# Odd mixer's end: memory heads taken up without the gain in between, and the output projection walked by halves of its contraction

### What is the reference?

```python
def odd_mixer(hn, positions, w_in, b_gate, ..., g_mh, w_out):
    z = hn @ w_in
    ...
    y_c = latent_attention(q_lat, kv_lat, k_pe, positions, ...)      # 8 heads x 64 columns
    h_m = mlstm_chunkwise(mq, mk, mv, mi + ..., mf + ...)            # 4 heads x 128 columns
    y_d = jax.nn.sigmoid(mo) * rmsnorm(h_m, g_mh).reshape(bsz, seq, MLSTM_HEADS * MLSTM_V)
    return jnp.concatenate([y_c, y_d], axis=-1) @ w_out              # 1024 x 1024

# afterwards: h = h + mix; then h = h + swiglu(rmsnorm(h), w_gate, w_up, w_down)
```

### Which lines change?

The gain of the output gate (`gains`) moves from ahead of the four memory heads' divisions to behind them. The low split of `od_out` piece (0, 3), which stood ahead of them, goes too: the pieces now come in the order (0,0), (0,1), (1,0), (1,1), (0,2), (0,3), (1,2), (1,3), and VectorE makes the low part of (1,1) behind the gain. The low parts of the first half's transposed output are made ahead of memory head 2 and no longer ahead of head 3. TensorE goes over pieces 0 and 1 of both column blocks, then transposes the memory half, then goes over pieces 2 and 3 of both. ScalarE splits (0,2) and (0,3) behind the squares, and VectorE behind the scaled memory output.

```diff
--- before.py
+++ after.py
@@ -89,6 +89,9 @@
 PIECES = []
 for _name, _n, _, _ in ITEMS:
     if _name == "od_up":
+        continue
+    if _name == "od_out":
+        PIECES += [(_name, _i, _j) for _half in range(2) for _i in range(_n) for _j in (2 * _half, 2 * _half + 1)]
         continue
     for _i in range(_n):
         PIECES += [(_name, _i, _j) for _j in range(4)]
@@ -411,9 +414,9 @@
             pe.matmul(out, left[0], right[1], start=False, stop=False)
             return pe.matmul(out, left[0], right[0], start=False, stop=stop)
 
-        def tokens_by_columns(pe, name, i, banks, n=512, rest=None, chunks=None, first=None, rest_at=2):
-
-            for j in range(4):
+        def tokens_by_columns(pe, name, i, banks, n=512, rest=None, chunks=None, first=None, rest_at=2, pieces=range(4)):
+
+            for j in pieces:
                 w = [v.rearrange("p (k n) -> p k n", k=2) for v in halves(pe, name, i, j)]
                 if j == rest_at and rest is not None:
                     rest()
@@ -1866,12 +1869,12 @@
                 for hd in range(HEADS, self.N):
                     copy(hd)
                     if hd == 8:
-                        split_upto(act, split_hi, "od_out", 0, 2, ahead=0)
+                        split_upto(act, split_hi, "od_out", 1, 0, ahead=0)
                     elif hd == 9:
                         odd_in.act_gate(act)
                         odd_out.gate(act)
                     elif hd == 10:
-                        split_upto(act, split_hi, "od_out", 0, 3, ahead=0)
+                        split_upto(act, split_hi, "od_out", 1, 1, ahead=0)
 
             def dve(self, dve, own):
                 def masked(hd):
@@ -1923,7 +1926,7 @@
                 between = {0: lambda: split("od_in", 4, 0), 1: lambda: rows(0), 2: lambda: rows(1), 3: maxima,
                            4: lambda: split("od_in", 4, 1), 5: lambda: split("od_in", 4, 2), 6: lambda: split("od_in", 4, 3),
                            7: lambda: split("od_out", 0, 0), 8: lambda: split("od_out", 0, 1),
-                           10: lambda: (odd_in.dve_gate(dve), split("od_out", 0, 2)), 11: lambda: split("od_out", 0, 3)}
+                           10: lambda: (odd_in.dve_gate(dve), split("od_out", 1, 0))}
                 dve.memset(v_aug[:, :, :, MV:], 1.0).then_inc(self.v_aug_ready, 1)
                 for hd in range(self.N):
                     masked(hd)
@@ -1937,9 +1940,8 @@
                                               ps[:, 6 + t, :].rearrange("p (h d) -> p h d", h=HEADS),
                                               rsum[:, t].unsqueeze(2).to_broadcast([P, HEADS, VD]),
                                               ALU.mult).then_inc(self.y_freed, 1)
-                odd_out.gains(dve, own)
                 for m in range(MH):
-                    if m == 3:
+                    if m == 2:
                         for b in range(2):
                             odd_out.low(dve, b)
                     dve.wait_ge(self.valued, HEADS + m + 1)
@@ -1950,6 +1952,8 @@
                     own(dve.reciprocal(den[:, 0], den[:, 0]))
                     dve.tensor_tensor(y_d[:, :, m, :], num[:, :, 0:MV], den[:, 0].unsqueeze(2).to_broadcast([P, T, MV]),
                                       ALU.mult).then_inc(self.y_freed, 1)
+                odd_out.gains(dve, own)
+                split("od_out", 1, 1)
 
         class OddOut:
             def __init__(self):
@@ -1983,6 +1987,7 @@
                     for t in range(T):
                         act.activation(junk[:, t, m], y_d[:, t, m, :], ACT.Square, scale=float(MV) ** -0.5,
                                        accum_out=ms[:, t * MH + m:t * MH + m + 1]).then_inc(self.tanh, 1)
+                split_upto(act, split_hi, "od_out", 0, 3, ahead=0)
                 for b in range(2, 4):
                     high(b)
                 split_upto(act, split_hi, "od_out", 1, 3)
@@ -2008,7 +2013,7 @@
                 for b in (2, 3):
                     self.low(dve, b)
                 for i in range(2):
-                    split_upto(dve, split_lo, "od_out", i, 3)
+                    split_upto(dve, split_lo, "od_out", i, 3, ahead=2 if i == 0 else BUFFERS - 1)
                     wait_used(dve, "od_out", i, 3)
                     for t in range(T):
                         o = h[:, t, i * 512:(i + 1) * 512]
@@ -2023,16 +2028,18 @@
                 last.then_inc(self.turned, 1)
 
             def pe(self, pe):
-                def rest():
-                    for b in (2, 3):
-                        pe.wait_ge(self.y, b - 1)
-                        self.turn(pe, b)
-                    pe.wait_ge(self.lo, 4)
-
                 pe.wait_ge(self.lo, 2)
                 odd_in.wait_z(pe, 5)
-                for i in range(2):
-                    tokens_by_columns(pe, "od_out", i, (4 + 2 * i, 5 + 2 * i), rest=rest if i == 0 else None)
+                for half in range(2):
+                    for i in range(2):
+                        if half == 0 and i == 1:
+                            pe.wait_ge(odd_attend.y_freed, T + MH)
+                        tokens_by_columns(pe, "od_out", i, (4 + 2 * i, 5 + 2 * i), pieces=(2 * half, 2 * half + 1))
+                    if half == 0:
+                        for b in (2, 3):
+                            pe.wait_ge(self.y, b - 1)
+                            self.turn(pe, b)
+                        pe.wait_ge(self.lo, 4)
 
         ADA_PER_LAYER = ADA_BLOCKS // 2
         ada_steps, ada_parts = sem("ada_steps"), sem("ada_parts")
```

### What did one profiled run look like?

One profiled execution on the slowest core, in us unless ns is written; L12 is line 12 of the kernel. 1 busy time (PEld: TensorE's weight loads), 2 busy tenths in 40 slices (PEclk: granted clock), 3 DMA queues, 4 the chain that ended last, 5 costly groups with the idle time before them and its releaser, 6 DMA issues.

```text
span 1344.6 us, 16265 instructions
## 1 busy us (share of the span) xinstructions
PE 1249.4 (93%) x6228; PEld 869.6 (65%) x6228; DVE 748.8 (56%) x1435; ACT 491.9 (37%) x841; POOL 27.0 (2%) x60
## 2 busy tenths in 40 slices
PE   5998999988989889999997997789999999999995
PEld 5997888876767678888767985554444544445442
DVE  5787777785666668777867997521222222222222
ACT  5444444444565444444446643311111111111112
POOL 0000000000000000000003000000000000000000
PEclk9999999999998899999998998889999999999998
DMA  8467776745231277666532502979999999999993
GB/s 278 149 230 271 250 250 249 251 166 192 83 126 54 103 281 251 250 250 250 188 118 71 188 2 99 372 309 417 407 426 428 430 429 426 430 428 430 428 429 161
DMA packets 116604, 354.66 MB, mean 264 GB/s; under 512 B 8282, under 2 KB 64275, under 8 KB 101170
## 3 DMA queue, kind: packets, MB, share of 16 engines
q1 hardware_dynamic: 110194, 328.48, 62.7%
q0 software_dynamic: 6336, 25.17, 4.7%
HBM read 352.58 MB, written 1.05 MB: 263 GB/s over the span
## 4 chain that ended last, share of the span: by engine, by line
PE 83%; DVE 8%; DMA 3%; ACT 3%; SPq 2%; issue 1%; DVEq 0%; ACTq 0%
PE ps L2657 16%; PE ps L410 14%; PE ps L412 14%; PE ps L411 14%; PE ps L2688 8%; PE ps L2646 4%; PE ps L2154 3%; DMA second_expert<-in_moe_w_up 2%; PE ps L2702 1%; SPq L1095 1%; DMA dense_weights<-in_ev_w_in 1%; PE ps L1004 1%; PE ps L2703 1%; PE ps L875 1%; DVE w_lo L384 1%
## 5 line engine op out<-in xcount | busy, mean ns | idle before, releaser
L384 DVE TENSOR_TENSOR w_lo<-dense_weights,w_hi 128x1024 fp32r<-128x1024 f32 (+1 forms) x228 | 273.4, 1212 | 114.2 <-ACT w_hi L379 113.4
L379 ACT CAST w_hi<-dense_weights 128x1024 fp32r<-128x1024 f32 (+1 forms) x228 | 234.8, 1043 | 249.5 <-PE ps L412 224.1
L410 PE MATMUL ps<-w_hi,xT_lo 128*128 128x512 f32 (+1 forms) x608 | 244.8, 403 | 19.2 <-DVE xT_lo L2305 6.0
L411 PE MATMUL ps<-w_lo,xT_hi 128*128 128x512 f32 (+1 forms) x608 | 238.2, 392 | 0.0
L412 PE MATMUL ps<-w_hi,xT_hi 128*128 128x512 f32 (+1 forms) x608 | 237.9, 391 | 0.0
L410 PEld LDWEIGHTS ps<-w_hi,xT_lo 128*128 128x128 f32 x608 | 116.2, 191 | 48.2 <-issue 14.3
L412 PEld LDWEIGHTS ps<-w_hi,xT_hi 128*128 128x128 f32 x608 | 116.2, 191 | 24.5
L411 PEld LDWEIGHTS ps<-w_lo,xT_hi 128*128 128x128 f32 x608 | 116.5, 192 | 23.4 <-issue 0.7
L2795 DVE TENSOR_TENSOR hnT<-ps,g_bc 128x512 f32<-128x512 f32 x32 | 22.1, 692 | 157.2 <-PE ps L2688 157.2
L2804 DVE SCALAR_TENSOR_TENSOR cmask<-g_v,ps 128x256 f32<-128x256 f32 x32 | 13.5, 422 | 167.3 <-ACT g_v L2746 167.3
L2746 ACT ACTIVATE g_v<-ps 128x256 f32<-128x256 f32 x32 | 12.3, 385 | 206.6 <-PE ps L2657 206.6
(11 more groups left out here) (415 smaller groups left out, 1826.2 us busy)
## 6 DMA issues: line engine op xcount, KB each, us to landing
ada_w<-in_ada_w POOLq DMA_DIRECT2D x12, 2048.0 KB, 11.9
dense_weights<-in_w_gate SPq DMA_DIRECT2D x22, 1024.0 KB, 7.1
dense_weights<-in_w_up SPq DMA_DIRECT2D x22, 1024.0 KB, 9.4
dense_weights<-in_w_down SPq DMA_DIRECT2D x22, 1024.0 KB, 5.0
dense_weights<-in_moe_w_gate SPq DMA_DIRECT2D x11, 2048.0 KB, 18.8
dense_weights<-in_moe_w_up SPq DMA_DIRECT2D x11, 2048.0 KB, 23.3
second_expert<-in_moe_w_gate SPq DMA_DIRECT2D x11, 2048.0 KB, 17.4
second_expert<-in_moe_w_up SPq DMA_DIRECT2D x11, 2048.0 KB, 22.1
```

What stands on the lines that cost most here:

```text
L379: act.copy(split_view(w_hi, name, i, j), piece(name, i, j)).then_inc(hi_ready, 1)
L384: dve.tensor_tensor(split_view(w_lo, name, i, j), piece(name, i, j), split_view(w_hi, name, i, j).bitcast(F32), ALU.subtract).then_inc(pie ...
L410: pe.matmul(out, left[1], right[0], start=start, stop=False)
L411: pe.matmul(out, left[0], right[1], start=False, stop=False)
```

### How long did it take before?

| What | Value |
|---|---|
| Median of three runs | 1345.63 us |
| Profiled execution, its own time | 1346.32 us |
| Its span in the profile | 1344.6 us |
| TensorE matmul busy | 1249.4 us (93%) |
| VectorE busy | 748.8 us (56%) |
| ScalarE busy | 491.9 us (37%) |
| Chain that ended last | PE 83%, DVE 8%, DMA 3%, ACT 3% |
| Mean granted TensorE clock | 0.973 |

### What happened to the run time?

Run time stayed within half a per cent, down by 0.46%.

The kernel takes 1339.3 us after the change (median of 19 runs, 1334.57 to 1343.4) against 1345.09 us before (19 runs). The ratio is 0.9954, with a 95% interval of 0.9942 to 0.9965: about 6.2 us faster (the two medians lie 5.8 us apart). In a second comparison (10 runs of the changed kernel, 31 of the kernel before) it was 0.9950 (0.9933 to 0.9967), about 6.7 us. The profiled execution took 1341.64 us, its span is 1339.9 us.

What follows compares the result with a forecast made beforehand. Where the change acts, TensorE waits for VectorE; the feed-forward behind is bound by TensorE. Earlier start 5.3 us plus full clock 2.4 us sum to 7.7 us, of which 7 are kept: 1338.5 us, range 1335.0 to 1342.5.

Steps and rivals of the forecast that it cites:

- The earlier start: End of the odd mixer: output products start near 449.9 us instead of 455.22, worth 5.3 us.
- The clock: Output products: TensorE hardly idles and keeps full clock; twelve matmuls at 0.23 instead of 0.43 us give 2.4 us.
- Both parts are needed: Output projection: 48 first-half matmuls, 10.9 us, last to about 460.8 us and hide the memory half, ready about 458.8.
- The feared loss: First feed-forward block: weights asked for near 461 us land far too late, TensorE loses clock, 1350 us; slower had chance 0.04.
- the feed-forward behind is bound by TensorE and passes the shift on: Feed-forward behind the odd mixer: TensorE-bound, so the earlier finish carries through; 7 us of 7.7 kept.
- small waits: Behind the change: possible new waits, for which the forecast kept 7 us of the 7.7 us sum.

### Why was the prediction right, and where it fell short?

The prediction was 1338.5 us with a range of 1335.0 to 1342.5 us; the measured time is 1339.3 us. The gain is 6.2 to 6.7 us over two comparisons where 7 was forecast.

**The main cause.** TensorE stood still because VectorE made a low split of a weight piece and the output gate's gain before it divided the memory heads. With both moved behind, the products of the output projection start 2.9 us after the transposes of the attention half begin instead of 8.2 us. From those transposes to the mixer's last residual addition (the stretch) it is 29.0 us instead of 36.8. Filling TensorE's gaps in the kernel before with idle matmuls, and changing nothing else, made that stretch 33.7 us and the kernel 3.5 us faster (ratio 0.9974, 0.9957 to 0.9991). So of the 7.8 us of the profiles about 3.1 are clock, lost by TensorE's idling, and 4.7 are the earlier start at full clock (7.59 to 2.91 us behind the transposes), of which the old order of the products kept only about 2.1 (its stretch was 33.0 us, with 1.4 of clock in it). No run separates the gain from the split, or either from the low parts that also moved.

The times of whole executions agree. A straight line through time against mean granted clock, with one slope for the 70 executions that were measured together (31 of before, 39 of four other kernels), has 0.85 us for each 0.001 of clock. At equal clock the changed kernel is 4.8 us below the one before (standard error 0.4), and the one with 25 idle matmuls in its gap, which put the values behind it off by 2.2 us, is 2.5 us above. For the new order alone the line leaves 0.3 us. For the early start with the old order it leaves 0.8 us, less than the 2.1 of its profile; that difference stays open. With the change the mean clock rose from 0.9758 to 0.9783, which by the line is 2.1 us more, the net of all places of the kernel. In the separate comparison of the short filling (23 executions) nothing clear of its error is left at equal clock: 0.2 us, standard error 0.8. These are estimates from the recorded times and clocks.

**The earlier start: right.** Forecast were the first division at 446.3 us, low parts done at 449.8 and products from 449.9, 5.3 us sooner. The trace has products from 450.62, in a profile that came to this place 0.68 us late: 449.94 on the scale of before. On the same scale the division is at 446.23 and the low parts end at 449.89. Of these 5.3 us 0.6 are clock too, since the values of memory heads 2 and 3 ran slow before.

**The clock: right in the mechanism, sized from one profile.** The prediction took 2.4 us for twelve matmuls at half clock. The filled kernel shows 3.1 us for the stretch, with the 0.6 us of those two heads' values. Missing was that the gap does not always cost it: two profiles with the divisions late and the new order idled 3.22 and 3.23 us and kept 1.00. Both had also run at a higher clock some 30 us before (0.89 and 0.85 from 412 to 420 us, against 0.50 to 0.53 in the six others), and what decides stays open. Forty-four executions of the kernel before had mean granted clocks of 0.973 to 0.981 and took from 1348.3 down to 1339.9 us, and the profiled one had 0.973, the lowest value among them. So its stretch of 36.8 us is that of a low-clock execution, and the 3.1 us are no average over executions. The Trainium skill, "TensorE: Matmul & The Clock Gate", section "What's actually happening", says that one and the same kernel runs 6, 11 or 14 matmuls at the low clock in different runs before the clock rises. That is about the ramp at a kernel's start; here the number behind the 3.2 us gap differed more, twelve products in one profile and none in two. The two levels are 1.2 and 2.4 GHz. The Trainium skill, same page, section "Wait — 56ns, not 53.3ns?", gives 426.7 and 215.7 ns between starts of 512-column matmuls. The trace agrees at the low level, 0.43 us, and has 0.23 us at the high one; the sums here use the measured 0.23.

**Both parts are needed: implied, and shown.** The sum let 48 matmuls, 10.9 us, hide the preparation of the memory half, put at 458.8 us. It was ready at 459.33 (458.65 on the scale of before), 2.3 us before TensorE came to it. With the early start and the old order, TensorE reached it after 24 matmuls, waited 2.4 us, then lost 1.4 us to the low clock: stretch 33.0 us, kernel 3.2 us faster (0.9976, 0.996 to 0.9993). With the new order and the late start no gain is clear of noise (1.0006, 0.9986 to 1.0027), and its stretch at full clock, 33.7 us, is that of the short filling with the old order. The new order hides a wait that the late start does not have: in the kernel before TensorE went from the products into the memory half's transposes without idle time (463.25 us).

**The feared loss: it did not come.** The prediction's way to a slower kernel was that the next feed-forward block's weights, now asked for late, would hold everything up. The first feed-forward block's weights were asked for 12.6 us later, and ScalarE waited 4.4 us for them. Its high parts were made from 469.66 us on, the low parts behind them from 471.22 on, and TensorE went on to 475.4 without a pause. The slack was enough.

**The step that failed: "the feed-forward behind is bound by TensorE and passes the shift on".** It did not pass all of it. Behind the first block TensorE idles about 2.3 us for the hidden activations of the feed-forward, which VectorE makes behind ScalarE, in the profiles before and after alike (489.78 to 492.03 after, 496.8 to 499.05 before). In both profiles of the change the clock fell there to half for some 3 us, some seven products behind the gap coming every 0.43 us, and the feed-forward took 1.6 and 1.5 us more. In five of the other six it did not; in the sixth, the kernel before with 25 idle matmuls in its gap, it did. Whether the change makes this fall more likely, or three of eight is chance, stays open. I had allowed 0.7 us for "small waits"; this one is larger. The remaining difference between the profiled pair (5.4 us ahead at the feed-forward's end, 4.7 us at the kernel's) did not recur: the second profile of the change has a span of 1337.4 us, 7.2 us below before. No run here follows it up.

The prediction gave 0.53 to a gain of more than 0.5% and 0.43 to less; the measured ratios, 0.9954 and 0.9950, stand on that border.

### What carries over to other kernels?

When the busiest engine waits for a helper engine, read what that helper does in between and ask who needs it: moving two operations of 1.2 us behind the divisions of four memory heads started the projection 4.7 us sooner at full clock. Then ask what the busy engine meets next, since an early start with the old order ran into a second wait and kept about half of the gain. And when a wait costs clock, do not size that from one profile: compare the times and mean clocks of many executions, try what filling the gap gives, and check that two profiles agree ahead of the place that the edit touches.

### What did the runs show that I had not expected?

- A gap of 3.22 to 3.23 us on TensorE brought the clock to half in the profile of before and not in two of another kernel with the same gap, which had run at a higher clock some 30 us earlier; the times of that kernel fall in two groups whose means are 5.9 us apart.
- The mean granted clocks of many executions told the kernels with this gap from those without it: below 0.975 in 25 of the 54 executions of the two kernels that have it, and in none of 58 of the kernels that have not.
- A gap of about 2.3 us further on was followed by half clock in three of eight profiles, at a cost of about 1.5 us each.
- Idle work is worth something: 12 and 7 small matmuls in gaps of the kernel before made it 3.5 us faster, where 25 and 7 gave nothing, since they outlasted the gap (5.75 us in 3.2): at equal clock that kernel is 2.5 us slower, and the clock gives as much back.
